# Recurrence gate products as 64 by 64 blocks, attention's q ahead of the last recurrence unit, and a new use of on-chip pages

### Which function is being tuned?

```python
proj = h @ w_in            # RG input, attention q,k,v, HGRN2 q,f,i,g (512 columns each), three gates of 1024
def rg_lru(x, w_a, b_a, w_x, b_x, lam):          # x: the causal width-4 convolution of the RG input
    xb = xf.reshape(B, S, RG_BLOCKS, RG_BLOCK)   # 8 blocks of 64 channels
    r = sigmoid(einsum('bsnc,ncd->bsnd', xb, w_a) + b_a)
    i = sigmoid(einsum('bsnc,ncd->bsnd', xb, w_x) + b_x)
    log_a = -8 * r * softplus(-lam)
    u = where(is_first, 1, sqrt(1 - exp(2 * log_a))) * (i * xf)
    # h[t] = exp(log_a[t]) * h[t-1] + u[t]
merged = sum_b sigmoid(gate_b) * (y_b @ w_branch[b])   # RG-LRU, stick-breaking attention, HGRN2
x = x + rms_norm(merged @ w_out)
x = x + rms_norm(square(relu(rms_norm(x) @ w_up)) @ w_down)
```

### What was edited?

The gate products become four products of 64 by 64 per channel tile, one in each quarter of the array. Those of the input gate (g = 1) write the other half of the partitions; ScalarE's tanh, now two of 64 partitions for that gate, puts them back, and the host exchanges the halves of the bias. Attention's q (four "own" units and their tile) comes ahead of the last RG unit, and the calls around it move by a place. The low part of a full unit is written over the unit itself, in its page, so the ring of four pages for wlo is gone and those pages take units from the start; the planned times that choose the pages are new. VectorE's gsum_part calls stand one step earlier.

```diff
@@ -32,8 +32,8 @@
-PLAN = ([("full", 5, range(4)), ("full", 0, range(1)), ("own", 4, range(4)), ("full", 0, range(1, 4)),
-         ("own", 1, range(4)), ("own", 7, range(4))]
+PLAN = ([("full", 5, range(4)), ("full", 0, range(1)), ("own", 4, range(4)), ("full", 0, range(1, 3)),
+         ("own", 1, range(4)), ("full", 0, range(3, 4)), ("own", 7, range(4))]
         + [("gate", (b, part), range(4)) for b in range(3) for part in range(2)]
         + [("val", 6, range(4)), ("full", 2, range(4)), ("full", 3, range(4))]
         + [("br", b, range(4)) for b in (0, 2, 1)]
...
@@ -50,9 +53,8 @@
     UNITS.setdefault((_kind, _what), _first)
     if _kind == "full":
         FULL_UNITS += range(_first, _first + len(_units))
-
-    _start = (STEP[-1] if STEP else 0) + (18 if _kind == "val" else 0)
-    STEP += [_start + (_u + 1) * (6 if _kind == "full" else 1) for _u in range(len(_units))]
+    _start = (STEP[-1] if STEP else 9.0) + (SUMS if _kind == "val" else 0)
+    STEP += [_start + (_u + 1) * PACE[_kind] for _u in range(len(_units))]
 NU = len(STEP)
 FULL_INDEX = {_u: _i for _i, _u in enumerate(FULL_UNITS)}
 U_K, U_V = (UNITS["full", w] for w in (W_SK, W_SV))
...
@@ -68,39 +70,37 @@
 N_PAGES = 46
-PG_HHI, PG_HLO, PG_WHI, PG_WLO = 0, 4, 8, 12
+PG_HHI, PG_HLO, PG_WHI = 0, 4, 8
 PG_XIN, PG_HGF, PG_RGXC, PG_HGB, PG_SBK, PG_SUMS, PG_SC = 16, 16, 16, 18, 18, 18, 19
 PG_XTOK, PG_FT, PG_GI, PG_SBV, PG_HID = 20, 24, 24, 24, 24
 PG_HGK, PG_STICK, PG_RGX, PG_RGU, PG_RGA, PG_RGW = 26, 26, 28, 30, 32, 34
 _LAST = STEP[-1] + 1
-OPEN = ([(p, -1, _LAST, None) for p in range(35, N_PAGES)]
+OPEN = ([(p, -1, _LAST, None) for p in (*range(12, 16), *range(35, N_PAGES))]
         + [(p, -1, STEP[FULL_UNITS[7]], None) for p in (28, 29)] + [(p, -1, STEP[U_GATE[0] + 3], None) for p in range(30, 34)]
-        + [(PG_HGB, STEP[U_SQ], STEP[U_K + 3], "b")]
+        + [(PG_HGB, STEP[U_G], STEP[U_K + 3], "b")]
         + [(p, STEP[U_GATE[0]], STEP[U_K + 3], "kd") for p in (26, 27)]
         + [(PG_RGW, STEP[U_GATE[4]], _LAST, "rgw")]
         + [(p, STEP[U_I], _LAST, "xtok") for p in range(20, 24)]
         + [(p, STEP[U_K + 1], _LAST, "ya") for p in (16, 17, 28, 29, 30, 31, 32, 33)]
-        + [(4 * i + u, STEP[U_V + u], _LAST, ("v", u)) for u in range(4) for i in range(4)]
+        + [(4 * i + u, STEP[U_V + u], _LAST, ("v", u)) for u in range(4) for i in range(3)]
         + [(p, STEP[U_BR[2]], _LAST, "av") for p in (26, 27)])
-
-
-def gone(U):
-
-    if U not in FULL_INDEX:
-        return STEP[U]
-    if U >= U_V:
-        return STEP[U_K + U - U_V] + 3
-    return max(STEP[U_GATE[4]] if U >= U_K else 0, 2 * U + 12)
 def landing_places():
     free = [[first, page, last, event, None] for page, first, last, event in OPEN]
     uses, places = {}, []
+    asked = 2.0
     for U in range(NU):
-        place = min((f for f in free if gone(U) <= f[2]), key=lambda f: (f[0], f[1]))
-        _, page, _, event, before = place
-        place[0], place[3], place[4] = gone(U), None, U
+        fits = [f for f in free if STEP[U] <= f[2]]
+
+        in_time = [f for f in fits if f[0] <= asked]
+        place = (min(in_time, key=lambda f: (f[2], f[0], f[1])) if in_time
+                 else min(fits, key=lambda f: (f[0], f[1])))
+        first, page, _, event, before = place
+
+        asked = max(asked, first) + (1.6 if U != 3 else 6.0)
+        place[0], place[3], place[4] = STEP[U], None, U
         uses[page] = uses.get(page, 0) + 1
         places.append((page, before, event, uses[page]))
     return places
...
@@ -135,8 +135,13 @@
         def raw_tile(U):
             return at(PLACES[U][0], 1024)
+        def low_tile(U):
+            return low_at[PLACES[U][0]][:]
+
         hhi, hlo = rounded("hhi", PG_HHI, [P, KT, S]), rounded("hlo", PG_HLO, [P, KT, S])
-        whi, wlo = rounded("whi", PG_WHI, [P, RING, 1024]), rounded("wlo", PG_WLO, [P, RING, 1024])
+        whi = rounded("whi", PG_WHI, [P, RING, 1024])
+
+        low_at = {page: rounded(f"low{page}", page, [P, 1024]) for page in sorted({PLACES[U][0] for U in FULL_UNITS})}
         xin, xtok = at(PG_XIN, KT, S), at(PG_XTOK, 4, D)
         hg_f, hg_b, f_t, hg_k = (at(p, 4, S) for p in (PG_HGF, PG_HGB, PG_FT, PG_HGK))
         rg_x, rg_m, rg_xc, rg_u, rg_a = (at(p, 4, S) for p in (PG_RGX, PG_RGX, PG_RGXC, PG_RGU, PG_RGA))
...
@@ -281,10 +286,7 @@
         def _(sp):
             def load_unit(U):
                 _, before, event, _ = PLACES[U]
-                if before in FULL_INDEX:
-
-                    sp.wait_ge(lo_dve, FULL_INDEX[before] + 1)
-                elif before is not None:
+                if before is not None:
                     sp.wait_ge(unit_used, before + 1)
                 elif event == "b":
...
@@ -293,7 +295,7 @@
                 elif event == "kd":
                     sp.wait_ge(kd_ready, 1)
                 elif event == "rgw":
-                    sp.wait_ge(rg_gate, 8)
+                    sp.wait_ge(rg_gate, 4)
                 elif event == "xtok":
                     sp.wait_ge(gsum_done, 4)
                 elif event == "ya":
...
@@ -528,11 +530,11 @@
             level_exp(1)
             level_exp(2)
+            copy_own(1, U_SQ)
             act.wait_ge(d_ready, 1)
             mark(a_.activation(f_t[:, :, 0:PREV], f_t[:, :, 0:PREV], ACT.Exp), d_exp)
             act.wait_ge(own_bk, 1)
             mark(a_.activation(qb[:], own_b, ACT.Exp), qb_exp)
-            copy_own(1, U_SQ)
             level_exp(3)
             act.wait_ge(unit_used, U_G + 4)
             mark(a_.activation(yc_tok[:], pown[:, 0, 0:256], ACT.Tanh, scale=half_rstd), g_tanh)
...
@@ -545,9 +547,13 @@
             def recurrence_gate(j):
-                for g, (dst, bias) in enumerate(((rg_a, half_b[:, j:j + 1]), (rg_u, half_b[:, 4 + j:5 + j]))):
-                    act.wait_ge(rg_gate, 2 * j + g + 1)
-                    mark(a_.activation(dst[:, j], pacc[:, (2 * j + g) % 4], ACT.Tanh, scale=0.5, bias=bias), rg_sig)
+                act.wait_ge(rg_gate, j + 1)
+                mark(a_.activation(rg_a[:, j], pacc[:, (2 * j) % 4], ACT.Tanh, scale=0.5, bias=half_b[:, j:j + 1]), rg_sig)
+
+                for r in range(2):
+                    rows, other = slice(OWN * r, OWN * r + OWN), slice(OWN * (1 - r), OWN * (2 - r))
+                    mark(a_.activation(rg_u[other, j], pacc[rows, (2 * j + 1) % 4], ACT.Tanh, scale=0.5,
+                                       bias=half_b[rows, 4 + j:5 + j]), rg_sig)
             def gate(b):
...
@@ -692,8 +698,8 @@
             def split_lo(F):
                 dve.wait_ge(hi_act, F + 1)
-                mark(v.tensor_tensor(wlo[:, F % RING], raw_tile(FULL_UNITS[F]), whi[:, F % RING].bitcast(F32),
-                                     ALU.subtract), lo_dve)
+                U = FULL_UNITS[F]
+                mark(v.tensor_tensor(low_tile(U), raw_tile(U), whi[:, F % RING].bitcast(F32), ALU.subtract), lo_dve)
             dve.wait_ge(par_in, 16)
             for k in range(KT):
...
@@ -871,7 +877,7 @@
             def recurrence_input(j):
-                dve.wait_ge(rg_sig, 2 * j + 2)
+                dve.wait_ge(rg_sig, 3 * j + 3)
                 mark(v.scalar_tensor_tensor(rg_u[:, j], rg_u[:, j], 1.0, rg_xc[:, j], ALU.add, ALU.mult), rg_ix)
             def gsum_part(i):
...
@@ -889,6 +895,7 @@
                                  rstd_all[:, 0:2].unsqueeze(2).to_broadcast((P, 2, 256)), ALU.mult))
             mark(v.tensor_scalar(sc[OWN:P, 3], attn_t[OWN:P, :], rstd_all[OWN:P, 3:4], None, ALU.mult), sc_dve)
             recurrence_input(3)
+            gsum_part(0)
             dve.wait_ge(rg_act, 9)
             step(v.scalar_tensor_tensor(rg_m, rg_xc, 1.0, rg_m, ALU.add, ALU.mult))
             after()
...
@@ -896,18 +903,16 @@
             starts = [b.rearrange("p j (c n) -> p j c n", n=OWN)[:, :, :, 0] for b in (rg_a, rg_m)]
             step(v.tensor_tensor(starts[0], starts[0], first[:, 0:1].to_broadcast((P, 4, S // OWN)), ALU.mult))
             mark(v.tensor_tensor(starts[1], starts[1], first[:, 1:2].to_broadcast((P, 4, S // OWN)), ALU.max), rg_mult2)
-            gsum_part(0)
+            gsum_part(1)
             split_lo(8)
-            gsum_part(1)
+            gsum_part(2)
             dve.wait_ge(rg_mult, 1)
             step(v.tensor_tensor(rg_u, rg_u, rg_m, ALU.mult))
-            gsum_part(2)
             split_lo(9)
+            gsum_part(3)
             dve.wait_ge(dve_step, n["dve_step"])
             for j in range(4):
                 mark(v.tensor_tensor_scan(rg_m[:, j], rg_a[:, j], rg_u[:, j], 0.0, ALU.mult, ALU.add), rg_out)
-                if j == 1:
-                    gsum_part(3)
             split_lo(10)
             split_lo(11)
             dve.wait_ge(on_a, 1)
...
@@ -1033,7 +1038,7 @@
                         pe.wait_ge(*((lo_dve, 1) if kk else (lo_first, 1)))
                     if group == 0:
                         pe.wait_ge(h_lo, k + 1)
```

(54 more changed lines are left out.)

### What did one profiled run look like?

One profiled execution on the slowest core, in us unless ns is written; L12 is line 12 of the kernel. 1 busy time (PEld: TensorE's weight loads), 2 busy tenths in 40 slices (PEclk: granted clock), 3 DMA queues, 4 the chain that ended last, 5 costly groups with the idle time before them and its releaser, 6 DMA issues.

```text
span 269.1 us, 4354 instructions; the slowest of 8 cores (263.8 to 269.1 us)
## 1 busy us (share of the span) xinstructions
PE 250.6 (93%) x1496; PEld 166.8 (62%) x1496; DVE 108.6 (40%) x173; ACT 103.0 (38%) x161; POOL 16.4 (6%) x47
## 2 busy tenths in 40 slices
PE   5399999698999999999999999999978999999983
PEld 5278876577654446689888888865543332466642
DVE  0458355997969532289522516401423000000002
ACT  1469569981440507980421167171012111100001
POOL 3003710012010000000000000000000000000000
PEclk9779999999999999999999999999999999999997
DMA  5999998993599999971999999999999999999961
GB/s 71 296 318 339 345 353 284 356 321 138 197 276 317 339 340 331 358 269 32 311 304 334 343 331 348 335 296 322 325 360 331 351 314 307 327 350 342 335 269 41
DMA packets 22773, 79.75 MB, mean 296 GB/s; under 512 B 2784, under 2 KB 3040, under 8 KB 22752
## 3 DMA queue, kind: packets, MB, share of 16 engines
q1 hardware_dynamic: 22608, 79.45, 89.4%
q10 hardware_dynamic: 144, 0.02, 0.1%
HBM read 79.20 MB, written 0.26 MB: 295 GB/s over the span
## 4 chain that ended last, share of the span: by engine, by line
PE 64%; SPq 12%; DMA 9%; ACT 6%; issue 3%; DVE 3%; POOL 1%; DVEq 0%; ACTq 0%; POOLq 0%
SPq L306 12%; PE pown L1088 11%; PE pacc L1046 7%; DMA arena<-in_wu 6%; PE pacc L1047 6%; PE pacc L1048 6%; PE pacc L1185 3%; DMA par<-in_par 3%; PE pown L1061 3%; PE pc L1227 3%; PE pacc L1088 3%; PE pside L1227 3%; PE pacc L1108 2%; PE pown L1108 2%; PE pown L1048 1%
## 5 line engine op out<-in xcount | busy, mean ns | idle before, releaser
L1046 PE MATMUL pacc<-hhi,whi 128*128 128x512 f32 x96 | 39.6, 412 | 4.9 <-DVE wlo L706 4.6
L1047 PE MATMUL pacc<-hlo,whi 128*128 128x512 f32 x96 | 38.6, 402 | 0.0
L1048 PE MATMUL pacc<-hhi,wlo 128*128 128x512 f32 x96 | 38.4, 400 | 0.0
L1088 PE MATMUL pown<-arena 128*64 128x512 f32 x128 | 28.6, 596 | 0.3 <-ACT arena L656 0.3
L1108 PE MATMUL pacc<-arena 128*64 128x256 f32 x160 | 24.2, 381 | 0.9 <-DMA arena<-in_wu 0.8
L1046 PEld LDWEIGHTS pacc<-hhi,whi 128*128 128x128 f32 x96 | 18.7, 195 | 9.9 <-issue 6.1
L695 DVE TENSOR_TENSOR wlo<-arena,whi 128x1024 fp32r<-128x1024 f32 x15 | 18.2, 1218 | 16.3 <-ACT whi L434 16.3
L1088 PE MATMUL pown<-arena,hown 128*64 128x512 f32 x96 | 23.4, 600 | 0.0
L1007 DVE TENSOR_TENSOR arena<-pacc,gains 128x256 f32<-128x256 f32 x1 | 0.4, 423 | 55.7 <-ACT arena L650 55.7
L434 ACT ACTIVATE whi<-arena 128x1024 fp32r<-128x1024 f32 x15 | 15.6, 1054 | 17.0 <-PE pacc L1048 14.2
L1048 PEld LDWEIGHTS pacc<-hhi,wlo 128*128 128x128 f32 x96 | 18.7, 195 | 4.2
(11 more groups left out here) (269 smaller groups left out, 368.1 us busy)
## 6 DMA issues: line engine op xcount, KB each, us to landing
arena<-in_wu SPq DMA_DIRECT2D x139, 512.0 KB, 15.6
arena<-in_xs SPq DMA_DIRECT2D x4, 512.0 KB, 15.9
arena<-in_xt SPq DMA_DIRECT2D x3, 512.0 KB, 11.1
arena<-in_xt SPq DMA_DIRECT2D x2, 256.0 KB, 7.5
arena<-in_wu SPq DMA_DIRECT2D x2, 256.0 KB, 7.7
arena<-in_rgw SPq DMA_DIRECT2D x1, 512.0 KB, 16.9
gains<-in_gains SPq DMA_DIRECT2D x1, 512.0 KB, 17.1
x_tok<-in_xo SPq DMA_DIRECT2D x1, 256.0 KB, 16.4
```

The costliest lines, as they stand in the source:

```text
L1046: mm(bank, left[0], right[0], start=(k == 0), stop=False)
L1047: mm(bank, left[0], right[1], start=False, stop=False)
L1048: last = mm(bank, left[1], right[0], start=False, stop=(k == KT - 1))
L1088: last = mm(bank[OWN * half:OWN * half + OWN], tile, raw_tile(U)[:, 512 * half:512 * half + 512], start=(k == 0), stop=(k == n_k - 1))
```

### How fast was the old version?

| what | before |
|---|---|
| median of three runs | 271.09 us |
| profiled execution: time | 270.76 us |
| profiled execution: span of its slowest core (core 6) | 269.1 us |
| spans of the 8 cores | 263.8 to 269.1 us |
| TensorE busy | 250.6 us (93%) |
| VectorE, ScalarE busy | 108.6, 103.0 us |
| DMA | 79.75 MB, mean 296 GB/s |
| mean granted TensorE clock, the two dies | 0.986, 0.991 |

### What was expected?

TensorE was taken to bound the kernel where the change acts, with the DMA queues also full in the MLP. 271.1 - 6.7 (products and waits) + 1.0 (new waits) = 265.4 us, range 262.3 to 269.3.

### What happened to the run time?

Run time went down by 3.1%.

The kernel after takes 262.64 us (median of four runs, 261.21 to 263.24) against 270.92 us for the kernel before, timed beside it: ratio 0.9686, 95% interval 0.9645 to 0.9727, 8.3 us faster. It was timed again later: 262.91 us against 270.05 us, ratio 0.9729 (0.968 to 0.9777), 7.1 us faster. The medians of that comparison and of the experiments leave out runs in which some cores had a lower granted clock and took longer (up to 310 us), and a ratio need not be the exact quotient of two medians.

What follows compares the result with a forecast made beforehand.

Steps and rivals of the forecast that it cites:

- the eight records of 64-column products: Gate products, per channel tile: all four quarters running together take half of 1.94 us, some 0.97 us; four tiles save 3.9 us.
- two waits of TensorE: Before the turn of q (2.0 us) and level 0 (0.8 us): moving q's turn later and attention's q ahead removes both.
- The estimate of 1 us of new waits: Around the recurrence: TensorE, nearly 7 us earlier, waits 1 us more on ScalarE (12.9 of 15 us busy), then VectorE.
- the DMA gap before 126 us: Loading queue, about 6.7 us idle in the 11 us before 126 us: should shrink by about TensorE's gain, nothing more won.
- the quarters running one after another: Gate products: eight records take 3.9 us a tile, 7.8 us more in all, about 277 us; chance of slower 0.08.

### Why was the prediction right, and the term that was off?

The main cause: TensorE sets the length of the stretch that the change touches, and the change takes 6.66 us out of its order between the start of the RG input's projection and the value tile. On the slowest core that stretch went from 86.7 to 80.0 us; what comes behind it, value tile to end, took 144.7 us before and after. 3.6 us come from the gate products in four quarters, 3.0 us from the new order; the new pages add nothing that can be measured.

**The gate products.** The prediction took the eight records of 64-column products to cost half of 1.94 us when all four quarters of the array run together: 0.97 us a tile, 3.9 us saved in four. Measured: 1.02 us a tile from the start of the group to the start of what follows, against 1.91 us, so 3.6 us in four. Alone on the old kernel the quarters gave 3.1 us of time and 3.7 us in the stretch; with the old products put back alone in the new kernel the stretch was 3.6 us longer (83.6 against 80.0 us). The half-measure shows the mechanism: with the same 64 by 64 products kept on the diagonal, so that four products share two quarters, a tile takes 1.93 us and the kernel 266.16 us instead of 262.91. A small block saves nothing by itself; it saves when another quarter works beside it. That is why the second gate's blocks are written to the other half of the partitions. The Trainium skill, TensorEngine Tiling (Array Packing), Key Properties, states that different tiles can load weights and multiply in parallel. The traces agree, at a factor of 1.9 (1.91 to 1.02 us).

**The order.** The prediction named two waits of TensorE, 2.0 us before the turn of q and 0.8 us before level 0, 2.8 us. Both are gone in the trace, and the stretch is 3.0 us shorter for it (83.6 us with the old products under the new order and pages, 86.7 us before): the turn now stands a unit behind the copy that it needs, and attention's q tile covers the time of level 0's chain over VectorE, ScalarE and GpSimd. On some cores the wait before the turn of q cost more than itself. In the three profiles with the old order (the kernel before, the quarters alone, the new pages alone) the granted clock fell from 1.00 to 0.50, 1.2 GHz of 2.4, right behind that wait on 8 of 24 cores; on core 1 of the kernel before it was 0.55 from 48.5 to 52 us, the wait ended at 48.39 us, and the products behind it started 0.43 us apart instead of 0.23. Their stretch was 0.8 to 0.9 us longer (87.4 against 86.6 us). On the 40 cores of the five profiles with the new order no such drop stands in the stretch. The prediction did not have this; the slowest core before did not have the drop.

**The estimate of 1 us of new waits was the term that missed.** It was argued that TensorE, 7 us ahead, would run into ScalarE and VectorE, 86% and 89% busy around the recurrence. ScalarE went up to 14.68 of 15 us, and TensorE still waited for neither of them there: its list of waits has none between the start of the RG input's projection and the value tile. High busy shares say that the engines are loaded, not that what TensorE needs comes last on them. Without this term the sum is 264.4 us, still 1.8 us over the first measured median.

**Loading.** The prediction said that the DMA gap before 126 us would shrink by about what TensorE gains, so that loading would not hold the end back. It closed (the share of 115 to 126 us went from 0.39 to 0.99), and no core waited for weights. But the new pages, which help to close it, bring no time that can be measured. With the old pages under the new order and products the kernel took 263.04 us and a gap remained (a share of 0.59 from 110 to 120 us); the kernel after took 262.91 us on another chip, and the stretch was 80.0 us in both. With the new pages alone it took 269.61 us beside 269.90.

Loading did hold back the end of the slowest cores before the change. In the kernel before, cores 3, 5 and 6, which were the latest to start the RG input's projection (36.0 to 37.7 us), waited 0.8 us for weights in the MLP and took 144.4 to 144.7 us from the value tile to the end. Core 7, like them at a granted clock of 1.00 from 126 to 260 us but without the wait, took 142.9 us. The difference, an estimate of what late weights cost there, is 1.5 to 1.8 us. In the kernel after, three cores took 143.0 to 143.1 us, a late one (36.9 us) among them. Its slowest core took 144.7 us for another reason: its granted clock was 0.88 from 190 to 197 us and 0.86 from 197 to 203 us. So the change also took a loss by loading off the slowest core, and a lower clock put as much back on it in this profile. The quarter products alone left that loss in place (1.1 us of waits, 145.0 us). Every kernel with the new order is without it; the new order with old products and old pages was not tried, so which part of the change removes it is not shown.

**The size.** Forecast was 5.7 us less, in a range with its low end at 262.3 us; measured were 8.3 us less in the first comparison (262.64 us, just inside that end) and 7.1 us less in the second. 6.7 us are in the stretch above. In the two profiles the rest, 1.5 us, lies ahead of it: the slowest core reached the RG input's projection at 37.73 us before and at 36.19 us after. 0.5 us of it stands ahead of the first product (11.13 and 10.63 us) and 1.0 us behind it. The granted clock from 10 to 20 us was 0.66 on the one core and 1.00 on the other, but core 6 of the kernel after, at 1.00, needed as long there as the slowest core before (26.60 us), so the clock does not settle it. When that projection starts varies by 1.8 to 4.8 us between the cores of one execution (33.3 to 38.1 us in a later profile of the kernel after), and a time that takes the slowest of eight cores carries it. Why one core is late and another not was not tried. The median core does not start the projection earlier after the change (34.3 us before, 35.0 and 34.5 us in the two profiles after), and the median core's span fell by 6.8 us. How much of the 8.3 and 7.1 us comes from the start, from late weights and from the granted clock is not shown.

The way by which it might have ended slower, the quarters running one after another, did not come about in any trace.

### What carries over to other kernels?

A block-diagonal product is worth cutting into blocks only if the blocks can be put into different quarters of the array; look for a second product with the same shape, and send its blocks to the other halves of the output if the reader can put them back for free. Where one engine is full, add up its own durations and waits in the stretch and compare that stretch between two marks on each core, at the same granted clock: here it gave the shares to 0.1 us, where the time of the slowest core left an interval of 2 us and more. A gap in the DMA share is not a cost until some engine waits for what it would have loaded; look for that wait on the cores that start latest. A stretch that takes as long as before can hide a loss that went and another that came, so compare its waits and its granted clock too.

### What did the runs show of the hardware?

The eight records of a tile run as two sets of four: the trace of the kernel after gives, for the quarter products (line 1194) of one tile, these two lines (durations min/median/max in ns, first and last start in us), the first for the whole group, the second for what starts before 77.5 us:

```profile
L1194 PE MATMUL pacc<-arena x8: 589/614/640, 77.2 to 77.7; 64*64 64x512 f32 x8
...
L1194 PE MATMUL pacc<-arena x4: 640/640/640, 77.2 to 77.3; 64*64 64x512 f32 x4
```

Four products start within 0.1 us and take 640 ns each, within what one of the full size took (592 to 697 ns in the kernel before). Among those four, by the kernel's addresses, the two of one gate come from different row halves and write the same PSUM bank, one its lower and one its upper 64 partitions, and they still ran together. The Trainium skill, TensorEngine Tiling (Array Packing), Gotcha 1: PSUM Pressure, says that different row tiles cannot access the same PSUM bank simultaneously; in this trace they overlap in one bank, in different halves of its partitions, and here the measurement decides. Two tiles on the same bank and the same partitions were not tried.

ScalarE pays for an exchange by the instruction, not by the partition: a tanh of 64 partitions by 512 took 683 ns, one of 128 partitions by 512 took 688 ns, so the third tanh of a tile is a whole one more.

Between the start of the RG input's projection and the value tile the eight cores of one execution agree to 0.1 us in the five profiles with the new order (79.97 to 80.02 us with the old pages under it, where that start lies 4.0 us apart between cores) and to 0.9 us in the three with the old one, where the granted clock of some cores fell to 0.50 right behind the 2.0 us wait before the turn of q.
